# Four changes of order in a hybrid backbone kernel: decay products, a stage load, a weight load, and the attention's products

### What does this kernel compute?

```python
# rwkv_scan_inputs, for each of two directions d
zd = z + mu[d] * (shift_seq(z, offset) - z)
r, k, v, lw, la = jnp.split(zd, RWKV_SPLITS, axis=-1)
w_log = -jax.nn.softplus(-(w0[d] + jnp.tanh(lw) @ w2[d])) - 0.5
decay = jnp.exp(-jnp.exp(w_log.astype(f32)))
a = jax.nn.sigmoid(a0[d] + la @ a2[d])          # 64-row products, as that of the decay
...
# neighbourhood_attention, for each block of queries
p = jax.nn.softmax(jnp.concatenate([s_lat, s_ctx], axis=-1), axis=-1)
out = p[..., :band] @ vb + p[..., band:] @ vc
```

### Which lines change?

It does four things. The slab load of tile NRW+3, which stood ahead of the attention's loop on SyncE, is issued inside the loop at tile NRW, behind the loads of the bias and of that tile's modulation rows. The decay and the rate products, which were issued in pairs on the two 64-row halves with one bank each, become four products one after the other, both segments of the decay first and then both of the rate; ScalarE's sigmoids and VectorE's scan follow that order. In the prologue the second bonus sum goes behind tile 7, the stores of the second direction are moved, and the load of the first stage follows at tile 8. In the attention, the weighted sum of unit p is issued ahead of the scores of unit p+2.

```diff
@@ sync_program
-                tile_load(sp, l, NRW + 3)
                 for hp in range(HP):
                     if hp + 1 < HP:
                         sp.wait_ge(a_bias.sem, a_bias.ready(l, hp))
                         load_bias(sp, l, hp + 1)
...
-                        if NRW < g < NT - 3:
+                        if g + 3 < NT:
                             tile_load(sp, l, g + 3)
@@ stage_pe
             def decay_and_rate(d):
...
-                for i, s in enumerate((1, 0)):
-                    for x in range(2):
-                        r, b = slice(64 * x, 64 * x + 64), 1 - x
-                        at_bank.free(b)
-                        nc.tensor.matmul(bank[6 + b][:, 0:SEGS[s][1] - SEGS[s][0]], SMALL[r, d * P:(d + 1) * P], LD[r, d, SEGS[s][0]:SEGS[s][1]],
-                                         start=True, stop=True).then_inc(pre_prod.sem, 1)
-                        at_bank.busy[b] = (pre_act.sem, pre_act.ready(l, hq, 8 * d + 2 * i + x + 1))
-                    mark(("both", s, d))
-                    yield COST[s] * 1.25
+                for x in range(2):
+                    r = slice(64 * x, 64 * x + 64)
+                    for s in (1, 0):
+                        yield small((("w", "a")[x], d), s, SMALL[r, d * P:(d + 1) * P], LD[r, d, SEGS[s][0]:SEGS[s][1]], pre_prod,
+                                    (pre_act.sem, pre_act.ready(l, hq, 8 * d + 2 * x + 2 - s)))
@@ steps of the prologue
                     yield from tile(6)
+                    yield from tile(7)
                     yield from bonus_sum(1)
-                    for t in range(7, 11):
+                    for t in range(8, 11):
                         yield from tile(t)
@@
-            prep, read = 4 * 1.25 * sum(COST) + 2 * 1.25 * out_cost, 3 * 1.25 * out_cost
+            prep, read = 6 * 1.25 * sum(COST) + 2 * 1.25 * out_cost, 3 * 1.25 * out_cost
@@ stage_act, preparation
-                    yield at(("both", 1, d)) - 1
+                    yield at(("w", d)) - 1
                     act.preload_act_table_set(SIGMOID)
-                    for i, s in enumerate((1, 0)):
-                        yield at(("both", s, d))
-                        for x, dst, bias in ((0, TMP[3], V_W0), (1, TMP[5], V_A0)):
...
+                    for x, dst, bias in ((0, TMP[3], V_W0), (1, TMP[5], V_A0)):
+                        yield at((("w", "a")[x], d))
...
+                        for s in (1, 0):
+                            nc.scalar.activation(dst[:, TSEG[s][0]:TSEG[s][1]], pair(6)[s], ACT.Sigmoid, bias=vec[:, bass.ds(hq + (bias + d * HP), 1)])\
+                              .then_inc(pre_act.sem, 1)
@@ stage_dve, preparation
-                    g = max(g + 1, at(("both", 0, d)) + 1)
+                    g = max(g + 1, at(("a", d)) + 1)
                     yield g
-                    dve.wait_ge(pre_act.sem, pre_act.ready(l, hq, k + 3))
+                    dve.wait_ge(pre_act.sem, pre_act.ready(l, hq, k + 2))
@@ stage_sp, prologue
                     if t == 7:
-                        for o in range(1, 5):
+                        store(1, 1)
+                    if t == 8:
+                        for o in (2, 3, 4):
                             store(o, 1)
                         stage_load(hq, 0)
                     next_load(t)
@@ attn_pe
                     pe.wait_ge(u_trc[l].sem, u_trc[l].ready(0, hp, p + 1))
+                    weighted(p)
                     if p + 2 < len(ps):
                         scores(p + 2)
-                    weighted(p)
                     fill(hp, 4 + 2 * p)
```

More of the change, by code:

```diff
@@ L1128, in preparation @@
                     k = 8 * d
-                    yield at(("both", 1, d)) - 1
+                    yield at(("w", d)) - 1
                     act.preload_act_table_set(SIGMOID)
-                    for i, s in enumerate((1, 0)):
-                        yield at(("both", s, d))
-                        for x, dst, bias in ((0, TMP[3], V_W0), (1, TMP[5], V_A0)):
[L1134 to L1140, removed]
+                    for x, dst, bias in ((0, TMP[3], V_W0), (1, TMP[5], V_A0)):
+                        yield at((("w", "a")[x], d))
+                        if d == 1:
+                            act.wait_ge(*((pre_dve.sem, pre_dve.ready(l, hq, 5)) if x == 0 else (stored[4].sem, stored[4].ready(l, hq, 32))))
+                        elif st == BODY:
+                            act.wait_ge(*((post_dve.sem, post_dve.free(l, hp, 4)) if x == 0 else (stored[4].sem, stored[4].ready(l, hp, 64))))
+                        act.wait_ge(pre_prod.sem, pre_prod.ready(l, hq, k + 2 * x + 2))
+                        for s in (1, 0):
+                            nc.scalar.activation(dst[:, TSEG[s][0]:TSEG[s][1]], pair(6)[s], ACT.Sigmoid, bias=vec[:, bass.ds(hq + (bias + d * HP), 1)])\
+                              .then_inc(pre_act.sem, 1)
                     act.preload_act_table_set(LOGEXP)
@@ L1143, in preparation @@
                     nc.scalar.activation(TMP[6], TMP[7], ACT.Square).then_inc(pre_act.sem, 1)
-                    yield max(at(("both", 0, d)) + 4, at(("norm", d)) - 1)
+                    yield max(at(("a", d)) + 4, at(("norm", d)) - 1)
                     act.wait_ge(pre_dve.sem, pre_dve.ready(l, hq, k + 2))
```

### Where does the old version spend its time?

How to read it: one execution, slowest core, us unless ns; L and a number is a source line. 1 busy time by engine, 2 the same in 40 slices (tenths; PEclk the granted TensorE clock), 3 DMA queues, 4 the chain that set the end, 5 groups by cost and what they waited for, 6 DMA issues and landing times.

```text
span 3567.2 us, 78540 instructions
## 1 busy us (share of the span) xinstructions
PE 3307.2 (93%) x33764; PEld 2594.8 (73%) x33764; DVE 1528.6 (43%) x2844; ACT 1170.1 (33%) x2475; POOL 828.3 (23%) x520
## 2 busy tenths in 40 slices
PE   6999999999999999899999889999999988889998
PEld 4777777777777787688888556676766666658886
DVE  3445454554355562300045464656464356430033
ACT  4333333332333433311112343433432334342222
POOL 1211111110122222122223122111111233334453
PEclk8999999999999999999999989999999999999999
DMA  5423333343355442111111133323233243413222
GB/s 194 134 92 114 106 103 113 92 125 126 93 180 164 149 154 66 46 65 63 61 53 60 64 93 114 89 85 95 74 112 97 87 128 131 150 61 100 94 89 77
DMA packets 246697, 364.84 MB, mean 102 GB/s; under 512 B 154096, under 2 KB 155376, under 8 KB 245888
## 3 DMA queue, kind: packets, MB, share of 16 engines
q1 hardware_dynamic: 226976, 294.57, 27.1%
q10 hardware_dynamic: 14976, 35.66, 2.6%
q0 software_dynamic: 4448, 30.24, 2.4%
HBM read 291.20 MB, written 69.21 MB: 101 GB/s over the span
## 4 chain that ended last, share of the span: by engine, by line
PE 76%; DVE 7%; issue 5%; ACT 4%; DVEq 2%; POOLq 2%; DMA 2%; POOL 1%; SPq 1%; PEld 0%; ACTq 0%; PEldq 0%
PE banks L278 20%; PE banks L279 17%; PE banks L280 17%; PE banks L1573 3%; PE banks L1560 2%; PE banks L1569 2%; POOLq L2286 1%; PE banks L947 1%; PE banks L386 1%; PE banks L1582 1%; PE banks L1528 1%; PE banks L973 1%; DVE arena L587 1%; POOL slot_rounded L857 1%; PE banks L1924 1%
## 5 line engine op out<-in xcount | busy, mean ns | idle before, releaser
L278 PE MATMUL banks<-hx_rounded,branch_weights_high 128*128 128x256 f32 (+1 forms) x1312 | 527.2, 402 | 65.0 <-POOL slot_rounded L857 18.8
L280 PE MATMUL banks<-hx_rounded,slot_rounded 128*128 128x512 f32 (+1 forms) x1624 | 575.2, 354 | 0.0
L278 PE MATMUL banks<-hx_high,weight_parts 128*128 128x512 f32 (+1 forms) x1560 | 555.7, 356 | 19.3 <-DVE hx_low L536 18.8
L857 POOL TENSOR_TENSOR slot_rounded<-slot,branch_weights_high 128x512 fp32r<-128x512 f32 x188 | 243.2, 1315 | 1404.8 <-ACT branch_weights_high L852 1403.5
L279 PE MATMUL banks<-hx_low,weight_parts 128*128 128x512 f32 (+1 forms) x1560 | 555.1, 356 | 0.0
L280 PE MATMUL banks<-hx_high,weight_parts 128*128 128x512 f32 (+1 forms) x1560 | 553.3, 355 | 0.0
L279 PE MATMUL banks<-resid_rounded,branch_weights_high 128*128 128x256 f32 (+1 forms) x1312 | 464.4, 354 | 1.1 <-issue 1.1
L278 PEld LDWEIGHTS banks<-hx_rounded,branch_weights_high 128*128 128x128 f32 x1312 | 251.7, 192 | 152.1 <-issue 94.9
L278 PEld LDWEIGHTS banks<-hx_high,weight_parts 128*128 128x128 f32 x1560 | 295.7, 190 | 68.5 <-issue 22.6
L280 PEld LDWEIGHTS banks<-hx_rounded,slot_rounded 128*128 128x128 f32 x1624 | 312.0, 192 | 45.1 <-issue 1.3
L280 PEld LDWEIGHTS banks<-hx_high,weight_parts 128*128 128x128 f32 x1560 | 295.4, 189 | 42.1
(11 more groups left out here) (242 smaller groups left out, 5785.6 us busy)
## 6 DMA issues: line engine op xcount, KB each, us to landing
slot<-in_w_mix SPq DMA_DIRECT2D x120, 512.0 KB, 4.0
slot<-in_w_ffn_in SPq DMA_DIRECT2D x88, 512.0 KB, 3.5
arena<-chunk_inputs SPq DMA_DIRECT2D x48, 640.0 KB, 4.2
arena<-in_w_ada SPq DMA_DIRECT2D x50, 512.0 KB, 4.5
slot<-in_w_ffn_out SPq DMA_DIRECT2D x44, 512.0 KB, 3.5
slot<-in_w_ada SPq DMA_DIRECT2D x40, 512.0 KB, 4.1
chunk_inputs<-arena SPq DMA_DIRECT2D x80, 256.0 KB, 3.6
arena<-side_projections POOLq DMA_DIRECT2D x16, 1152.0 KB, 6.2
```

The lines of the kernel that those rows point to most:

```text
L278: first = nc.tensor.matmul(out, w_hi, x_hi, start=start, stop=False)
L280: return first, nc.tensor.matmul(out, w_lo, x_hi, start=False, stop=stop)
L857: last = nc.gpsimd.tensor_tensor(slots_r[g % 3][:, half], slots[g % 3][:, half], weights_high(g)[:, half], ALU.subtract)
```

### How long did it take before?

| | |
|---|---|
| time before, median of 3 | 3570.24 us (3568.97 to 3571.26) |
| profiled execution, its own time | 3568.97 us |
| its span | 3567.2 us |
| granted TensorE clock, mean | 0.975 |
| TensorE busy (PE) | 3307.2 us, 93% |
| VectorE busy (DVE) | 1528.6 us, 43% |
| ScalarE busy (ACT) | 1170.1 us, 33% |
| GpSimd busy (POOL) | 828.3 us, 23% |
| chain that ended last, share of PE | 76% |
| PE waits at L973 (decay and rate) for ACT sigmoids L1139, and for L1119 | 7.2 us in 10 waits, 3.7 us in 5 |
| PE wait at L1528 for the staged operands | 3.7 us, once |
| slab load for a tile, issue to landing, median | 4.0 us |
| staged operands' load, issue to landing, median | 4.2 us |

### What did the forecast say?

The prediction took TensorE, busy 93% of the span, to set the end. Its four parts (products 11, stage load 11, slab load 10, scores 4 us) sum to 36 us, taken as 34: 3604 us, between 3580 and 3625.

### Did it help?

Slower: a run takes 1.2% more time than it did.

The kernel after the change took 3614.47 us (median; 3610.11 to 3615.04) against 3570.17 us (3568.97 to 3571.26): ratio 1.0120, 95% interval 1.0104 to 1.0136, some 43 us (37 to 49). The profiled execution took 3615.32 us, its span 3613.5 us.

A forecast was written before the change was run, and what follows sets the result against it.

The forecast's parts named there:

- The decay and rate products: Preparation calls: lost overlap costs 1.28 us in each of 16, about 20 us; returning sigmoid waits leave 11 us.
- The 10.9 us: Decay and rate products: present TensorE waits on sigmoids, put at 10.9 us, some of which the change gives back.
- The slab load: Start of attention: slab queued behind bias copies and row loads comes 7 us late; 6 us layer 0, 4 layer 1.
- The stage load: First stage load, one tile later: TensorE waits about 6 us in layer 0, 5 more in layer 1; 11 us.
- The scores behind the weighted products: Attention: scores start about 1.1 us later, passed on where VectorE waits for them; 4 us over some 24 units.
- The way to the other side: Whole kernel: separated products remove sigmoid waits, filler hides late loads; about 3562 us, chance 0.06 for faster.

### Why was the prediction right in direction and size, and wrong in part of its reasons?

It forecast 3604 us (3580 to 3625), slower; the change took 3614.5 us, a loss of some 43 us against the 34 foreseen. The loss has four sources, each measured alone: the decay and rate products in sequence +16.4 us (10.3 to 22.5), the attention's late slab load +13.2 us (8.2 to 18.2), the prologue's later stage load +5.7 us (2.1 to 9.3), and the weighted products ahead of the scores +4.6 us (1.1 to 7.9). Together they make 39.9 us. The prediction gave these parts 11, 10, 11 and 4 us: the stage load, put too high, made up for part of what the first two lacked, and that is luck.

**The decay and rate products: the amount was near, the reason was wrong.** The prediction held that pairs on two 64-row halves overlap, that issuing them one after the other costs 1.28 us in each of 16 calls, about 20 us, and that the waits on sigmoids would shrink and give back 9. With the overlap alone taken away (both products on the same half, the order as before) the kernel lost only 3.9 us (0.7 to 7.1): the first 512-column pair took 1.98 us in place of 1.67, and TensorE was busy 5.5 us longer, not 20. There the waits for sigmoids at these products did shrink, from 7.2 to 2.8 us. In the changed kernel they grew: TensorE's waits for ScalarE's sigmoids were 7.2 us at these products and 5.0 at the tile behind them, and after the change 8.9 and 13.2 us. The 10.9 us that the prediction counted as waits on sigmoids held 3.7 us of waits for copies of finished tiles. So 11 us foreseen against 16.4 measured is near by luck. What the order costs instead lies in two places.

- In the prologues, where no chunk stands between the products, TensorE waits about a microsecond before the rate's products and again before the next tile. Behind these waits the granted clock falls: the products that follow take 0.63 us in place of 0.39. The mean clock of layer 1's prologue is 0.89 instead of 0.95, and it takes 79.5 us instead of 73.0; layer 0's takes 91.2 instead of 86.7. With an extra product in each wait, and the chain of products and sigmoids as it was, the clock stayed at 0.99 and 1.00, the prologues took 73.2 and 86.1 us, and the loss fell from 16.4 to 5.7 us (1.8 to 9.6). So filling the waits bought back the 11 us of the prologues. This does not make all of the 11 us the fall of the clock, since the extra products lifted the clock above its level before the change (0.95 and 0.96). By busy time, 6.5 of the 11.0 us are TensorE working longer on the same products (82.9 to 85.6 us in layer 0, 61.9 to 65.7 in layer 1), with the lower clock and the lost overlap in it, and 4.5 us are longer standing. That this clock has two levels and is set by how busy the engine has lately been is what the Trainium skill states in "TensorE: Matmul & The Clock Gate", Part 1, "What's actually happening"; the trace agrees, with 0.63 and 0.39 us for the same product.
- In layer 1's chunk stages (682.1 us before, 689.0 with this part alone) TensorE's waits at one chunk product for ScalarE's copies rose from 0.9 to 7.2 us, in six waits. Before three of them (3.1 us) the rate's sigmoids, a table load of 1.28 us and a square of 0.84 us come on ScalarE right ahead of the copies; before the other three (4.1 us) stands a rounding for which ScalarE waited 2.0 to 2.9 us on its slab. What makes the latter dearer than before stays open. In layer 0's chunk stages nothing was lost (810.3 and 809.6 us): some waits grew, but five others of 8.9 us in sum went away.

**The slab load: the wait was right, what holds the queue was half wrong, and the price was too low.** The prediction saw that ScalarE would stand at the late slab ahead of the copy that the weighted products need, and put it at 6 us in layer 0 and 4 in layer 1; with this part alone the attention lost 13.0 and 2.3 us. It named the 32 bias copies and two row loads as what the slab queues behind. The bias copies cost next to nothing: with the slab behind them but ahead of the row loads the kernel was at +1.4 us (2.1 less to 5.0 more) and the wait was gone. The row loads wait for TensorE's own row products (the first load was issued at 1010.94 us, just when a row product that began at 1010.24 us and took 0.64 us had ended), so the queue stood from 997 to 1011 us with the slab behind them. The moment of the slab's issue was foreseen well, about 1002 us against 1002.6 with this part alone. The landing was mis-sized: 7.0 us in that run and 6.6 in the whole change, not 4, which made TensorE's wait 9.6 us in place of 6. And nothing was put on the time behind the wait: at a clock of 0.97 in place of 0.99 the same products of layer 0's attention kept TensorE busy 3.4 us longer. The Trainium skill, in "PSUM — Partial Sum Buffer", "Engine vs sequencer instructions", calls ScalarE's queue strict FIFO; the trace agrees: in the changed kernel a copy of 1.01 us stood behind a rounding that waited 9.60 us for its slab, and TensorE waited 9.03 us for that copy.

**The stage load: right in kind, over-sized.** It put 6 us on layer 0 and 5 on layer 1. With this part alone TensorE waited for staged operands 4.9 us in layer 0 (none before) and 6.8 in layer 1 (3.7 before), 8.0 us more in all, and the kernel lost 5.7 us (2.1 to 9.3). The load of layer 0 was issued 6.8 us later, about the one tile that was foreseen; in the whole change it was 11.6 us later, with the products in sequence ahead of it, which alone lengthen this prologue by 4.5 us.

**The scores behind the weighted products: the amount was right, the path for the most part another.** 4 us were foreseen and 4.6 measured alone (1.1 to 7.9). The trace of that run shows 4.7 us in each layer's attention, more than its timing. The prediction had the later scores pass on through VectorE's softmax. TensorE's waits for that softmax rose by 1.2 us in layer 1 and not at all in layer 0 (5.3 us in both); most of the growth is 3.3 us at ScalarE's copy of the transposed probabilities in layer 1, and 3.8 us at the modulation rows' products in layer 0. What lengthened these waits was not tested.

**The way to the other side**, that separate products would remove the waits on sigmoids and filler would hide the late loads, did not happen: those waits grew by 9.9 us, from 12.2 to 22.1, and the filler stands in the same in-order program behind the wait.

### What carries over to other kernels?

A lost overlap costs little where the engine would have waited anyway (3.9 us here, where about 20 were feared): ask first what stands before and behind the products, and look at the granted clock of the stretch, not at busy time alone. A load in an in-order issue queue is as late as the last semaphore of the entries ahead of it, so look at what those entries wait for and not at how many there are. And before moving work on an engine that is itself not the bottleneck, see what comes right behind that work in the engine's program.

### What did the runs show of the hardware that was not expected?

Two waits of TensorE in one call, of 0.99 and 0.87 us, were followed by half clock: with the products in sequence alone the 512-column products ran at 0.63 us from 2100.30 us on in layer 1, where they took 0.39 to 0.40 us behind a single wait of 0.23 us in the kernel before. Filling each wait with a float32 product of 1.13 us on the timeline shortened that prologue from 79.5 to 73.2 us, by more than the four added products took (4.5 us). Where the attention of layer 0 begins, a 512 KB slab load took 6.6 us to land, against a median of 4.0 us over the kernel before; it took 7.0 us right behind two row loads, with the slab load alone late, and 6.6 us when it went ahead of them, so the row loads are not the reason, and no run shows what is.
